# Wide products with unread results in the last MLA steps and in the retention rounds

## The edit

`keep_clock(n)` issues n products of the identity with itself repeated four times (128 x 512, float32r) into the bank `Z_BANK`, whose contents nobody reads afterwards. The wait for that bank to be free moves from behind the retention rounds to MLA step 30. Steps 30 to 34 of the MLA stage get 2 + 3 such products each. Four more follow the MLA stage. In the retention rounds each `ret_transpose` is followed by 6 (first three rounds) or 1, each `ret_inner` by 2 and each `ret_output` by 2.

```diff
+                def keep_clock(n):
+
+                    for _ in range(n):
+                        pe.matmul(banks[:, Z_BANK, :].rearrange("p (b n) -> p b n", b=4), ident_r[:],
+                                  ident_r[:].unsqueeze(1).to_broadcast([P, 4, P]), start=True, stop=True)
+
                 for a in MLA_STEPS:
+                    if a == MLA_UNITS - 2:
+                        pe.wait_ge(S["z_free"], L * PER["z_free"] + Z_UNITS)
                     if a < MLA_UNITS and a % T:
                         mla_scores(a)
+                    if a >= MLA_UNITS - 2:
+                        keep_clock(2)
                     ret_project(a, 0)
                     mla_probs(a - 1)
+                    if a >= MLA_UNITS - 2:
+                        keep_clock(3)
                     ret_project(a, 1)
                     mla_output(a - 2)
...
                 pe.wait_ge(S["s_exp"], L * PER["s_exp"] + PER["s_exp"])
+                keep_clock(4)
                 pe.wait_ge(S["o_free"], L * PER["o_free"] + PER["o_free"])
                 for n in range(1, RET_UNITS + 3):
                     if n <= RET_UNITS:
                         ret_transpose((n - 1) // T, (n - 1) % T)
+                        keep_clock(1 if n > 3 else 6)
                     if 2 <= n < RET_UNITS + 2:
                         ret_inner((n - 2) // T, (n - 2) % T)
+                        keep_clock(2)
                     if n >= 3:
                         ret_output((n - 3) // T, (n - 3) % T)
-
-
-                pe.wait_ge(S["z_free"], L * PER["z_free"] + Z_UNITS)
+                        keep_clock(2)
```

## What the kernel has to compute

```python
for layer in range(2):
    h = rms_norm(x, attn_norm[layer])
    (d_q, d_k, d_v, m_cq, m_ckv, m_krope, r_q, r_k, r_v, r_g) = split_cols(h @ w_in[layer])
    o_diff = diff_attention(d_q, d_k, d_v, ...)        # 4 heads of 2 x 64
    o_mla = mla(m_cq, m_ckv, m_krope, ...)             # 4 heads, causal softmax
    o_ret = retention(r_q, r_k, r_v, r_g, ...)         # 4 heads of 64, chunks of 128
    x = x + concatenate([o_diff, o_mla, o_ret]) @ w_out[layer]
    h = rms_norm(x, ffn_norm[layer])
    x = x + (silu(h @ w_gate[layer]) * (h @ w_up[layer])) @ w_down[layer]
return rms_norm(x, final_norm)
# retention, for each chunk i of a head (q, k rotated, k scaled):
#   inner = (q_i @ k_i.T * decay) @ v_i
#   cross = (q_i @ state) * xi ;  state = chunk_decay * state + (k_i * zeta).T @ v_i
#   o = silu(g) * (group_norm(inner + cross) * gn_w + gn_b)
```

## Baseline

| | before |
|---|---|
| median of 3 runs | 2776.22 us (2773.59 to 2781.3) |
| profiled execution, its own time | 2776.76 us |
| its span in the profile | 2775.0 us |
| mean granted TensorE clock | 0.95 |
| TensorE busy | 2597.4 us, 94% |
| VectorE busy | 1560.8 us, 56% |
| ScalarE busy | 1107.1 us, 40% |
| GpSimd busy | 1039.7 us, 37% |

### Profiler output for the unedited kernel

The page is one execution under the profiler, slowest core; times in us unless marked ns, Lnnn a source line. Parts: engine busy times, 40 slices in busy tenths (PEclk is TensorE's granted clock), DMA queues, the critical chain, the costliest instruction groups (busy, mean ns, idle before and its releaser), DMA issues. The chain is left out here.

```text
span 2775.0 us, 43012 instructions
## 1 busy us (share of the span) xinstructions
PE 2597.4 (94%) x12940; PEld 2228.0 (80%) x12940; DVE 1560.8 (56%) x3033; ACT 1107.1 (40%) x2567; POOL 1039.7 (37%) x1229
## 2 busy tenths in 40 slices
PE   6999988889999999999989998988998999999997
PEld 5999877767778888888879998776776888888886
DVE  4666554473455445477656765544726544545785
ACT  4444543352532232244444455434515232322444
POOL 3455522183154544301034554222812555442012
PEclk9999999958999999999999999998599999999999
DMA  5111101121223332483331101012022323335633
GB/s 173 28 36 41 30 15 37 38 84 61 103 73 110 106 110 93 148 292 96 103 107 31 34 19 39 6 37 89 32 91 76 111 84 104 110 104 207 231 95 122
DMA packets 238651, 243.06 MB, mean 88 GB/s; under 512 B 27904, under 2 KB 170752, under 8 KB 238464
## 3 DMA queue, kind: packets, MB, share of 16 engines
q1 hardware_dynamic: 238464, 240.83, 27.0%
HBM read 173.14 MB, written 67.63 MB: 87 GB/s over the span
## 5 line engine op out<-in xcount | busy, mean ns | idle before, releaser
L2319 POOL TENSOR_TENSOR fw_a_lo<-fw_a_raw,fw_a_hi 128x512 fp32r<-128x512 f32 x132 | 178.7, 1354 | 520.6 <-DVE fw_s_raw L1913 520.6
L2319 POOL TENSOR_TENSOR fw_s_lo<-fw_s_raw,fw_s_hi 128x512 fp32r<-128x512 f32 x176 | 231.4, 1327 | 54.6 <-ACT fw_s_hi L1422 54.6
L718 PE MATMUL banks<-ht_hi,da_hi 128*128 128x512 f32 x496 | 192.9, 389 | 0.0
L718 PE MATMUL banks<-ht_lo,da_hi 128*128 128x512 f32 x496 | 192.9, 389 | 0.0
L718 PE MATMUL banks<-ht_hi,da_lo 128*128 128x512 f32 x496 | 192.9, 389 | 0.0
L718 PE MATMUL banks<-w_diff_hi,ht_hi 128*128 128x384 f32 x512 | 181.2, 354 | 6.3 <-DVE ht_lo L1609 4.3
L718 PE MATMUL banks<-w_diff_hi,ht_lo 128*128 128x384 f32 x512 | 172.9, 338 | 0.0
L718 PE MATMUL banks<-w_diff_lo,ht_hi 128*128 128x384 f32 x512 | 172.8, 337 | 0.0
L2158 POOL TENSOR_TENSOR qk_rot<-rope_a,rope_b 128x512 f32<-128x512 f32 x64 | 82.6, 1291 | 211.7 <-DVE rope_b L1638 211.7
L1666 DVE TENSOR_REDUCE stats<-banks 128x1 f32<-128x1024 f32 (+3 forms) x192 | 138.3, 747 | 29.8 <-PE banks L919 24.9
L718 PE MATMUL banks<-h_t_hi,fw_s_hi 128*128 128x512 f32 x352 | 139.9, 398 | 12.2 <-DVE h_t_lo L1917 8.2
(11 more groups left out here) (351 smaller groups left out, 7647.5 us busy)
## 6 DMA issues: line engine op xcount, KB each, us to landing
da_raw<-act_scratch SPq DMA_DIRECT2D x154, 256.0 KB, 2.7
fw_a_raw<-in_w_gate_dram SPq DMA_DIRECT2D x88, 256.0 KB, 3.0
act_scratch<-act_s SPq DMA_DIRECT2D x66, 256.0 KB, 3.0
w_diff_raw<-in_w_in_dram SPq DMA_DIRECT2D x24, 512.0 KB, 6.0
fw_a<-in_w_up_dram SPq DMA_DIRECT2D x44, 256.0 KB, 3.2
fw_a_raw<-in_w_up_dram SPq DMA_DIRECT2D x44, 256.0 KB, 2.9
act_scratch<-act_zero SPq DMA_DIRECT2D x44, 256.0 KB, 2.4
act_scratch<-act_one SPq DMA_DIRECT2D x44, 256.0 KB, 2.8
```

The lines of the kernel that those rows point to most:

```text
L718: mm = pe.matmul(bank, lhsT, rhs, start=first and i == 0, stop=last and i == len(pairs) - 1, skip_group_check=resumes)
L2319: pool.tensor_tensor(w[1][:], w[2][:], w[0][:].bitcast(F32), ALU.subtract).then_inc(S["f_lo"], 1)
```

## Expected

TensorE's half clock was taken to set the retention round, GpSimd at full clock. Gains of 2.2, 1 and 2.5 us less 0.7 made 5 us a layer, 10 in both, shaded to 8: 2768 us, range 2757 to 2798.

## On the chip

The edit cost 0.75% of the run time.

| | before | after |
|---|---|---|
| median | 2777.23 us (2771.66 to 2781.3, 8 runs) | 2798.64 us (2789.02 to 2806.38, 8 runs) |
| ratio, 95% interval | | 1.0075 (1.0061 to 1.009) |
| profiled execution, its own time | 2776.76 us | 2800.43 us |
| its span in the profile | 2775.0 us | 2798.6 us |
| mean granted TensorE clock | 0.95 | 0.96 |

A forecast was written before the change was run, and what follows sets the result against it.

The forecast's parts named there:

- That the clock would stay up: Retention rounds: TensorE keeps the full clock while busy about 3.4 of 4.2 us, as it did at 5.79 of 10.
- likeliest case: Whole kernel: the clock stays up, 10 us gained in both layers, shaded to 8, giving 2768 us.
- the stated worry: Before the decay load: the hole after 555 us remains and may leave the clock low for a window or two.
- That the half clock set the pace of the rounds: Steady retention rounds: TensorE's half clock sets the 4.56 us round; full clock gains 0.25 us in about nine, 2.2 us.
- The prediction's own bound: Retention rounds at full clock: GpSimd then sets the round, busy 4.15 us of each 4.56.
- TensorE's own round at the full clock: Retention rounds: TensorE needs 4.56 / 2 plus five wide products of 0.217 us, 3.4 us.
- The run-out and the first output products: End of the retention stage and first output products: an estimated gain of 2.5 us a layer.
- The first rounds: First retention rounds: a gain of about 1 us a layer, with GpSimd already at 9.68 of 10.
- The end of the MLA stage: Last MLA steps: added wide products delay them, a cost of 0.7 us a layer.
- The way to the other side: Retention rounds: clock stays down, rounds take 6.7 us, 24 us lost a layer, about 2824 us; slower by over 0.3%: 0.28.

## Looking back

### Why the prediction was wrong

**The main cause.** The kernel became 21 us slower because TensorE was at the half clock (0.50, the 1.2 GHz level) for 51.2 us of the first layer's retention rounds and nearly as long in the second's, and there five wide products per round lengthened its round from 4.56 to 6.80 us, past the 4.16 us in which GpSimd does a unit. From the first decay product to the first output projection the two layers took 97.45 and 96.02 us against 87.20 and 87.15. With the wide products of the later rounds taken out and all others kept, the kernel took 2777.6 us (ratio to before 1.0001, 0.9987 to 1.0015). With those in the rounds kept and the earlier ones taken out it took 2809.24 us.

**That the clock would stay up (likeliest case, 2768 us, -8): wrong, and this is the step that failed.** The argument was that a busy share near 3.4 us in 4.2 would hold it, as 5.79 us of 10 still went with the full clock at the end of the MLA stage. In the first layer the clock survived the 2.42 us hole before the decay load, which had been the stated worry, and fell 6.6 us after the load had landed, behind two pauses of 1.42 and 0.97 us in the fourth round; in the second of them TensorE waited for GpSimd to get through a 2.36 us weight part. In the second layer it fell at 1949.20, right behind a hole of 2.34 us, came back after 3.4 us, and fell again behind a pause of 0.88 us in the fourth round. Thirty-six more wide products a layer, in rounds 4 to 7 alone and partly in those pauses, moved the long fall to 608.0 us in the first layer. Whether the pauses or the small number of products in these rounds brought the fall about was not separated, and a pause is not needed for one: with the round products alone the clock fell at 2015.34 in an ordinary round with five wide products, behind 20.48 us of which TensorE was busy for 20.38. The profile of the kernel before did show the pauses: 0.3 to 1.2 us, two in each of rounds 4 to 7.

**That the half clock set the pace of the rounds, so that a full one would gain 0.25 us in each: wrong as well.** TensorE's 4.56 us round was read as the pace of the stage. In the same trace GpSimd starts its low part of the decay product every 4.15 to 4.17 us from unit 4 to unit 13 (one step of 3.87), idle for about 0.3 us of each: TensorE was ahead by more than it lost, and GpSimd was the limit already. The prediction's own bound, 4.15 us of GpSimd's work in a round, was right; what it missed is that the kernel before ran at it. From the first of these low parts to the last the first layer took 68.90 us before, 68.79 with the clock held by eight products a round, and 79.15 with the change, and this difference of 10.25 us is the whole of that layer's loss. That it is GpSimd that sets the 4.16 us is read from its rows; no run made its work lighter.

**TensorE's own round at the full clock: under-sized.** The prediction halved 4.56 us and added 5 x 0.217 us, 3.4 us in all. Measured: 3.86 us with five wide products and 4.57 us with eight. The difference gives 0.24 us a product and leaves about 2.7 us for the rest, not 2.28. TensorE's share does not halve: the output part of a round takes 2.09 us at the half clock and 1.24 us at the full one. The 3.86 us was held only while TensorE caught up after a stretch at the half clock; GpSimd's starts stood 4.12 to 4.27 us apart in the same rounds.

**The run-out and the first output products (-2.5 us): nothing.** From GpSimd's last low part to the first product with `w_out` it was 17.35 us before, 17.34 with the change and 17.34 with the clock held.

**The first rounds (-1 us): nothing.** With the clock held through them they took 25.0 us against 25.1. Two of GpSimd's steps from one unit to the next take about 6.5 us there, 0.28 us of it idle, before and with the clock held alike; the prediction had read GpSimd as nearly full there and booked a gain all the same. It also counted 112 added products a layer; the change adds 124.

**The end of the MLA stage (+0.7 us): not seen.** The last store product there moved by 2.42 us, as one ahead of the added products had by 2.40. With the early products alone the retention stretch grew by 0.8 us, but behind the rounds: 9.54 us against 8.63 from the last mixed row to the first `w_out` product, with the clock down longer.

**The way to the other side: right in kind, right in price, wrong in extent.** It was named as a round of 6.7 us if the clock stays down; it was 6.80. It put the loss at 24 us a layer; a layer that never got the full clock lost 24.8 us, in the kernel with the wide products in the rounds alone. The full change had the clock down for about seven and a half rounds, and lost 10.25 and 8.87 us.

**What would have been won.** With eight products a round the clock did stay up in the rounds, and the time was 2774.83 us against 2774.55 before on the same chip (ratio 1.0001, 0.9992 to 1.0011). So even the likeliest case's condition did not give its 8 us: in the first layer GpSimd kept its pace of 4.2 us, and TensorE's own round was as long as before, 4.57 us, which late in the second layer held GpSimd up. Six or seven products in a round were not tried; a shorter round of TensorE would still have met GpSimd's 4.16 us.

The Trainium skill, TensorE: Matmul & The Clock Gate, Part 1, says that the clock depends on how busy TensorE has been recently, idle for the lower state and busy for the upper. The trace agrees on the two levels. It does not agree that being busy in the profile's records is enough for the upper one: TensorE counted as busy in 51.2 of 51.2 us at 0.50 after the change, and in 90 of 90 us with the round products alone.

**Open.** What raised the clock at 621.4 us is not settled. In both layers it rose within 1 us of the start of unit 11's transposes, but with the round products alone it did not rise there in the first layer and had risen earlier in the second. The two profiled spans differ by 23.6 us, and the two stretches account for 19.1. The rest lies outside them: 2.1 us ahead of the first layer's stretch (where 2.4 us had gathered before the first added product) and 2.4 us between the two layers' stretches. No experiment was made on it.

### What to carry to other kernels

To lift a slow clock pays only where that engine sets the pace. Here TensorE's round was 4.56 us long and gapless, and yet GpSimd, one unit every 4.16 us with 0.29 us idle, was the limit: compare how far apart each engine's starts of one unit stand before booking a gain.

Work added to hold the clock is a bet with a price on either side: take its cost at the half clock (here 2.24 us on a 4.56 us round) and at the full clock (1.2 us for five), and set both against what the full clock saves in that stage. TensorE's own 4.56 us fell to about 2.7 us, but the kernel that held the clock through the rounds had eight products of 0.24 us in each. Look for pauses in the timeline and not only at the busy share, and at each irregular round: where the clock had been held up to the rounds, it fell behind a wait for another engine's bulk work or in or just behind a light round. With the round products alone one fall had neither, so filling the pauses alone is no guarantee.

### What the runs showed of the hardware

- A TensorE that the profile shows busy without a break for 90 us (570 to 660) stayed at the half clock, with five 128 x 512 products in each 6.80 us round; the clock was down for 112.6 us in all. The same code also ran at the full clock, for 23.9 us after 621.4 in the changed kernel and for 20.5 us with the round products alone.
- Pauses of 1.42 and 0.97 us, close together, preceded a fall. A hole of 2.42 us at 564.2 behind a run of wide products did not bring one, but holes of 2.34, 2.80 and 2.41 us at the same place of other layers and kernels were followed by falls of 3.4 to 6.8 us. In these runs the length of one pause does not decide it.
- Going from the half to the full clock took the small float32r products of the output part from about 0.28 us apart to about 0.17 us, less than a factor of two; the wide ones went from 0.45 us to 0.24 us.
- Runs of the changed kernel spread over 17 us (2789.02 to 2806.38, 8 runs), those of the kernel before over nearly 10 us (8 runs), and those with eight products a round over 6 us (2773.24 to 2779.65, 10 runs).
